# A streaming-encoder layer on eight cores: who issues the weight write-backs of the first block, six bf16 slots, and the first norm and shifted copies on other engines

**Profile.** How to read it: one execution, slowest core, us unless ns; L and a number is a source line. 1 busy time by engine, 2 the same in 40 slices (tenths; PEclk the granted TensorE clock), 3 DMA queues, 4 the chain that set the end, 5 groups by cost and what they waited for, 6 DMA issues and landing times.

```text
span 3235.5 us, 52996 instructions; the slowest of 8 cores (3221.1 to 3235.5 us)
## 1 busy us (share of the span) xinstructions
PE 3011.5 (93%) x16350; PEld 1400.4 (43%) x16350; DVE 1904.1 (59%) x3105; ACT 1451.5 (45%) x2233; POOL 1244.6 (38%) x1318
## 2 busy tenths in 40 slices
PE   4688686899999999999999999999999999999887
PEld 2343232344444444444444444444444444444443
DVE  3443364664677548754577637765576646774485
ACT  4576355454353525445263424534253543634151
POOL 4134123064343533365243634454333643433141
PEclk9899898999999999999999999999999999999999
DMA  9899798855665559555674567554584556654543
GB/s 280 250 320 311 266 312 262 306 189 196 181 168 176 189 186 222 156 189 168 203 206 152 178 206 204 172 167 164 200 224 157 186 196 184 168 176 140 173 134 124
DMA packets 197408, 650.47 MB, mean 201 GB/s; under 512 B 21648, under 2 KB 58512, under 8 KB 184976
## 3 DMA queue, kind: packets, MB, share of 16 engines
q1 hardware_dynamic: 172320, 570.50, 56.4%
q0 software_dynamic: 24816, 76.59, 7.4%
HBM read 528.29 MB, written 85.46 MB: 190 GB/s over the span
## 4 chain that ended last, share of the span: by engine, by line
PE 76%; DMA 10%; ACT 4%; DVE 3%; issue 3%; POOL 2%; SPq 1%; DVEq 0%; ACTq 0%; POOLq 0%
PE PS L459 38%; PE PS L554 11%; PE PS L765 8%; PE PS L678 6%; DMA weights_bf<-WR 4%; PE PS L693 3%; DMA WR<-weights 3%; PE PS L728 3%; PE PS L606 1%; PE PS L587 1%; ACT WR L797 1%; PE PS L602 1%; SPq L1735 1%; DMA WR<-weights_bf 1%; ACT FR L836 1%
## 5 line engine op out<-in xcount | busy, mean ns | idle before, releaser
L459 PE MATMUL PS<-BA,WR 128*128 128x512 bf16 x3328 | 740.9, 382 | 23.8 <-DVE WR L1156 21.9
L459 PE MATMUL PS<-BB,WR 128*128 128x512 bf16 x3072 | 698.8, 383 | 25.4 <-DMA WR<-weights_bf 23.3
L1106 DVE SCALAR_TENSOR_TENSOR FR<-PS,PAR,FR 128x511 f32<-128x511 f32 x704 | 508.6, 746 | 71.8 <-ACT ZHT L1061 36.1
L459 PEld LDWEIGHTS PS<-BA,WR 128*128 128x128 bf16 x3328 | 327.2, 99 | 426.1 <-issue 42.1
L459 PEld LDWEIGHTS PS<-BB,WR 128*128 128x128 bf16 x3072 | 300.2, 99 | 384.3 <-issue 41.9
L554 PE MATMUL PS<-WR,BB 128*128 128x512 bf16 x2048 | 456.3, 382 | 8.9 <-ACT WR L797 6.2
L1512 POOL TENSOR_TENSOR RET<-FR 128x512 bf16<-128x512 f32 x176 | 224.3, 1274 | 486.7 <-ACT FR L1048 486.7
L1058 ACT ACTIVATE FR<-PS,PAR 128x512 f32<-128x512 f32 x352 | 272.9, 777 | 240.9 <-PE PS L459 216.0
L1512 POOL TENSOR_TENSOR RET<-XFS 128x512 bf16<-128x512 f32 x128 | 160.2, 1271 | 498.9 <-DVE XFS L1103 497.3
L554 PEld LDWEIGHTS PS<-WR,BB 128*128 128x128 bf16 x2048 | 200.4, 99 | 250.7 <-issue 20.1
L765 PE MATMUL PS<-WR,RET 128*128 128x512 bf16 x1320 | 289.1, 380 | 13.3 <-DVE ST L1103 7.0
(11 more groups left out here) (152 smaller groups left out, 3848.1 us busy)
## 6 DMA issues: line engine op xcount, KB each, us to landing
WR<-weights_bf SPq DMA_DIRECT2D x651, 512.0 KB, 4.5
weights_bf<-WR SPq DMA_DIRECT2D x95, 512.0 KB, 14.6
WR<-weights SPq DMA_DIRECT2D x26, 1024.0 KB, 13.1
Y<-weights SPq DMA_DIRECT2D x22, 1024.0 KB, 13.8
RET<-weights SPq DMA_DIRECT2D x20, 1024.0 KB, 14.7
RET<-UM SPq DMA_DIRECT2D x128, 135.0 KB, 6.2
XFS<-UM SPq DMA_DIRECT2D x128, 135.0 KB, 6.2
h_kept<-T POOLq DMA_DIRECT2D x32, 512.0 KB, 5.3
```

The costliest lines, as they stand in the source:

```text
L459: ins = pe.matmul(out, lhsT=W[:, kt, cols], rhs=X[:, kt, :], start=kt == 0, stop=kt == 7)
L1106: return dve.scalar_tensor_tensor(out=out, in0=in0, scalar=scalar, in1=in1, op0=op0, op1=op1)
```

**Starting point.**

| | us |
|---|---|
| median of 3 runs (3237.28 to 3367.34) | 3244.05 |
| the profiled execution's own time | 3238.21 |
| its span, slowest core (core 2) | 3235.5 |
| spans of the eight cores | 3221.1 to 3235.5 |
| mean granted clock of TensorE | 0.975 to 0.978 |
| busy in the span: TensorE, VectorE, ScalarE, GpSimd | 3011.5, 1904.1, 1451.5, 1244.6 |

**Reference program.**

```python
h = layer_norm(x, ln0_g, ln0_b)
z = h @ w_in[i]
cv, cg, q, k, v, g, ga, gb = jnp.split(z, SPLIT_IDX, axis=-1)
u = cv * jax.nn.sigmoid(cg)
u = causal_depthwise_conv(u, conv_dw_w[i], conv_dw_b[i])      # width 31
u = jax.nn.silu(layer_norm(u, conv_ln_g[i], conv_ln_b[i]))
y_conv = u @ w_conv_o[i] + b_conv_o[i]
...                                  # rotary on q and k, 4 heads
r = chunk_retention(q, k, v, log_gamma)
r = head_group_norm(r, ret_gn_g[i]).reshape(bsz, seq, RET_V)
y_ret = (jax.nn.silu(g) * r) @ w_ret_o[i]
mix = jax.nn.sigmoid(ga + b_gate[i, 0]) * y_conv + jax.nn.sigmoid(gb + b_gate[i, 1]) * y_ret
h = layer_norm(DEEPNORM_ALPHA * h + mix @ w_out[i], ln1_g[i], ln1_b[i])
a = causal_depthwise_conv(h @ w_ffn_up[i], ffn_dw_w[i], ffn_dw_b[i])   # width 3
a_gate, a_val = jnp.split(a, 2, axis=-1)
f = (jax.nn.silu(a_gate) * a_val) @ w_ffn_down[i]
e = (p[i] @ w_ple[i]) * jax.nn.sigmoid(h @ w_ple_gate[i] + b_ple_gate[i])
h = layer_norm(DEEPNORM_ALPHA * h + f + e, ln2_g[i], ln2_b[i])
```

**Change tried.** The write-backs are no longer issued by SP: ScalarE issues each behind its own cast (`write_back` in its program), and that of a tile cast by VectorE behind ScalarE's next cast. The bf16 ring has six slots from the first chunk on, as no float32 place lies in `WR` any more; three new places are two halves of `T` ("t0", "t1") and the other half of SF ("s2"), and `STAGE` is rewritten. In the up-projection the places are y0 and y1. Casts stand up to two chunks earlier in the programs of ScalarE and VectorE. SP waits for the four tiles of x before it issues the first weight load, and issues 7 loads at the start. The first norm is computed by VectorE: (x - mean) * gain in place, then * 1/sqrt + bias into the bf16 tile, and GpSimd scales and biases the float32 tile afterwards for the store. The 32 shifted copies of the first block are issued by GpSimd behind that. The bf16 copy and the squares of the first block's convolution lie in `T`, so they wait until h is stored, and squares follow each output. `JOBS` and `LATER` would allow a second pass of chunks; `LATER` is empty, so it is one pass in both kernels. `written_back`, `kept_by` and the `again` conditions follow from that and do nothing here. The code of the later blocks gives the same instructions.

```diff
+        TH = T[:].rearrange("p t c -> p (t c)").bitcast(BF16)
+        YBS = [FRB[:, 0:4096].rearrange("p (f t) -> p f t", f=8), TH[:, 0:4096].rearrange("p (f t) -> p f t", f=8)]
+        SQS = [FRB[:, 4096:8192].rearrange("p (f t) -> p f t", f=8), TH[:, 4096:8192].rearrange("p (f t) -> p f t", f=8)]
         REGION = {
-            "w": WR[:, 4:6, :].rearrange("p s c -> p (s c)").bitcast(F32),
+            "t0": T[:, 0:2, :].rearrange("p t c -> p (t c)"), "t1": T[:, 2:4, :].rearrange("p t c -> p (t c)"),
+            "s2": SF[:, 0:2, :, :].rearrange("p h d e -> p (h d e)"),
...
-        STAGE = ("w s y0 y1 r0 r1 w s r0 r1 w s r0 r1 w s r0 f0 f1 r1 w s y0 y1 f0 f1 w y0 y1 f0 f1 w "
-                 "y0 y1 f0 f1 w u f0 f1 w u f0 f1 w u w ra rb w ra rb w ra rb w "
-                 "w y0 y1 w y0 y1 w y0 y1 w y0 y1 w y0 y1 w y0 y1 w y0 y1 w "
-                 "w u ra rb x w u ra rb x w u ra rb x w u").split()
+        STAGE = ("s y0 y1 r0 r1 ra rb s y0 y1 r0 r1 s y0 s2 u r0 r1 s t0 t1 r1 y0 y1 f0 f1 s r1 y0 y1 f0 f1 "
+                 "y0 y1 f0 f1 u f0 f1 u f0 f1 u f0 f1 u ra rb u ra rb ra rb ra rb ra "
+                 "rb ra y0 y1 y0 y1 y0 y1 y0 y1 y0 y1 y0 y1 y0 y1 y0 y1 y0 y1 y0 y1 "
+                 "y0 y1 u ra rb x u ra rb x u ra rb x u ra rb").split()
+        LATER = []
+        JOBS = [(0, i) for i in range(NW)]
...
-                first_pass = len(staged) < NW
-                if first_pass:
-                    s = order.popleft()
...
-                else:
-                    s = (n - staged[-1] - 1) % NSLOT
+                s = n % NSLOT
...
+                act.activation(out=WR[:, wslot[staged[k]], :], in_=stage_of(k), func=AF.Copy).then_inc(act_cast, 1)
+                if k > 0 and by_dve(k - 1):
+                    write_back(k - 1)
+                write_back(k)
+
+            def write_back(k):
...
+                slot = wslot[staged[k]]
+                act.wait_ge(*cast_done(k))
+                act.dma_start(out=wb_d[JOBS[k][1]], in_=WR[:, slot, :]).then_inc(w_kept[slot], 16)
...
             act.preload_act_table_set("silu_and_others")
-            normalise(0, 0, 0)
-            normalise(0, 0, 1)
-            cast(0)
-            normalise(0, 0, 2)
-            normalise(0, 0, 3)
-            cast(1)
-            cast(2)
+            cast(0, 0)
+            cast(0, 1)
+            cast(0, 2)
             for tt in range(4):
                 xt_out(0, tt)
-            cast(3)
+            cast(0, 3)
+            cast(0, 4)
+            cast(0, 5)
             for f in range(8):
                 conv_gate(0, f)
                 if f % 2 == 1:
-                    cast(3 + f)
-                    cast(4 + f)
+                    cast(0, 5 + f)
+                    cast(0, 6 + f)
             rope(0)
             act.wait_ge(c_par, 16)
+            act.wait_ge(*cast_done(13))
             for f in range(8):
                 conv_out(0, f)
...
-                    if b == 0 and j % 2 == 1 and j < 18:
-                        cast(60 + j - 1)
+                    if j % 2 == 1 and j < 16:
+                        cast(b, 62 + j - 1)
                 silu(NJ - 1)
+                cast(b, 78)
+                cast(b, 79)
+                if b == 0:
+                    act.wait_ge(*cast_done(79))
...
+            def x0_gain(tt):
...
+                step(stt(T[:, tt, :], T[:, tt, :], lnc(0, tt, 12), GV[:], ALU.subtract, ALU.mult))
+
+            def x0_cast(tt):
...
+                stt(XB[:, tt, :], T[:, tt, :], lnc(0, tt, 14), BV[:], ALU.mult, ALU.add).then_inc(xb_made, 1)
...
-            for tt in range(2):
+            for tt in range(4):
+                pool.wait_ge(xb_made, tt + 1)
+                step(pool.tensor_scalar(out=T[:, tt, :], in0=T[:, tt, :], scalar1=lnc(0, tt, 14), scalar2=1.0, op0=ALU.mult, op1=ALU.mult))
+                settle()
+                tt2(T[:, tt, :], T[:, tt, :], BV[:], ALU.add).then_inc(h_made, 1)
                 h_store(0, tt)
+            pool.wait_ge(halo_u, 1)
+            pool.wait_ge(*cast_done(6))
+            for k in range(32):
+                if k % 16 == 0:
+                    pool.wait_ge(*P.freed(("cv", 0, 3 + 4 * (k // 16))))
+                half, g, tap = k // 16, k // 4 % 4, k % 4
+                pool.dma_start(out=UR[half][32 * tap:32 * tap + 32, :, g, :],
+                               in_=U[32 * g:32 * g + 32, 4 * half:4 * half + 4, tap:tap + 540]).then_inc(ur0_here[half], 16)
...
+                if k == 15:
+                    sp.wait_ge(u_kept, 1)
+                    for half in range(2):
+                        sp.wait_ge(ur0_here[half], 256)
+                if k in (24, 25):
                     sp.wait_ge(cw_kept, 16)
+                    sp.wait_ge(*P.full(("dw", 0, 7)))
+                if k in (19, 20):
                     sp.wait_ge(*P.full(("e", 0)))
...
-            def write_back(i):
-                s = wslot[staged[i]]
-                sp.wait_ge(*cast_done(i))
-                sp.dma_start(out=wb_d[i], in_=WR[:, s, :]).then_inc(w_kept[s], 16)
...
+            for tt in range(4):
+                sp.wait_ge(x0_here[tt], 16)
-            for i in range(6):
+            for i in range(7):
                 stage_load(i)
...
-                    ahead = sum(1 for k in staged if k < n) + (3 if name[0] in ("cg", "cv") else 1)
+                    ahead = sum(1 for k in staged if k < n) + (2 if name[0] in ("cg", "cv") else 1)
...
-                p = wprev[n]
-                if p is not None:
-                    slot_free(sp, n)
-                else:
-                    sp.wait_ge(*cast_done(NW - 1))
+                slot_free(sp, n)
```

More of the change, by code:

```diff
@@ L396, in build_nc @@
         staged = []
-        order = collections.deque(range(4))
         loads = [0] * NSLOT
@@ L1013, in _ @@
                         xt_out(b + 1, tt)
-                    if b == 0:
-                        for i in range(48, 56):
-                            cast(i)
+                    for i in range(46, 56):
+                        cast(b, i)
                     conv_gate(b + 1, 0)
@@ L1080, in _ @@
                         conv_mean(b + 1)
-                    if i == 3 and b == 0:
-                        cast(82)
-                        cast(83)
-                    if i == 7 and b == 0:
-                        cast(84)
-                        cast(85)
-                        cast(86)
+                    if i == 3:
+                        cast(b, 83)
+                    if i == 7:
+                        for k in range(84, 89):
+                            cast(b, k)
                 if b + 1 < nblk:
@@ L1633, in _ @@
                 rstd(0, 0, tt)
-            for tt in range(2, 4):
-                h_make(0, tt)
             pool.wait_ge(c_par, 16)
```

242 lines of the change are left out of this document (118 added, 124 removed).

**Outcome.** New time over old: 0.9931, so faster.

The changed kernel takes 3222.85 us (median of 5 runs, lowest 3215.02). By it the changed kernel stands to the kernel before as **0.9931** (95% interval 0.9909 to 0.9952): 22 us of 3244, 0.7% less. The same kernel run again (e10, the last experiment) stands at 0.9965 (0.9927 to 1.0003), which is 11 us. So the gain is 11 to 22 us as far as these two measurements tell, and the second alone does not quite show it. The profiled execution took 3220.09 us (span 3218.5, core 1), 17.0 us less in span. My sum had 33 us against the profiled execution: about half of that is seen there, two thirds by the first ratio, one third by the second.

A forecast was written before the change was run, and what follows sets the result against it. Before 630 us DMA was taken as the bound, with 67.6 us of holes to win; later blocks as TensorE-bound. Terms summed to 33 us off the profiled 3238.2, plus 5.8 for the median: 3211 us, range 3165 to 3262.

The forecast's parts named there:

- Budget: Before 630 us: 67.6 us in which the DMA engines have nothing to do, taken as all the change could win.
- 120 to 140 us, +13: Convolution tail: casts ahead of it let five loads and two write-backs more fill the DMA hole, 13 us won of 15.6.
- ScalarE's issues -2: 95 write-back issues moved to ScalarE, mostly covered by its idle time: 2 us lost, bounds 0 and 10.
- Rival B: The holes move: each saved hole returns as a wait for a place one stage later; 3240 us, chance 0.15.
- 360 to 420 us, +14: Around wo: six slots let two second-block chunks come early and 56 to 61 be cast earlier; 14 us won of 21.6.
- 420 to 510 us, -7: Up-projection: two float32 places instead of three make a pair take 11.5 us instead of 10.65; 7 us lost.
- Rival C: Two places throttle the up-projection to about 15.6 us a pair, costing 40 us instead of 7; 3244 us, chance 0.12.
- 510 to 560 us, +10: Behind the last up-projection: six slots fetch the convolution's weights ahead; 10 us won of 16.5.
- After 560, +5: At 629.4 us the 6.22 us wait behind bf16 loads goes, and part of a 3.5 us hole; 5 us won.
- Shifted copies, 0: First block's copies issued by GpSimd, done at 75 us: no effect, bounds 10 lost to 5 won.
- Rival D: Shifted copies starve on the software queue, delaying the convolution's second half; 3256 us, 3345 at worst, chance 0.06.
- Rival A: All holes close and 140 to 360 us runs at 345 GB/s too; 3158 us, chance 0.15.

The follow-up runs named there:

- e3: Changed kernel with all write-backs issued by SP again, slots, places and cast order kept: ratio 0.9976 to the kernel before.
- e5: Kernel before with only the write-backs moved to ScalarE; four slots, old places and order kept: ratio 1.0009 to the kernel before.
- e1: Changed kernel with the first block's gates ahead of the waiting casts and the conv weights stored behind stage load 14: ratio 0.9922 to the kernel before.
- e9: e1 with chunks 21, 22, 24 and 25 in other places and casts 14 and 15 ahead of the silu: ratio 0.9932 to the kernel before.
- e4: Changed kernel with a third float32 place in the up-projection, losing carried state of heads 2 and 3: ratio 0.9916 to the kernel before.
- e2: Changed kernel with the first block's 32 shifted copies issued by SP again, ahead of the conv-weight store: ratio 0.9974 to the kernel before.
- e8: Changed kernel with a third float32 place in the up-projection and all write-backs issued by SP: ratio 0.9947 to the kernel before.
- e7: e1 with SP issuing the write-backs of the up-projection only (chunks 56 to 77): ratio 0.9927 to the kernel before.
- e6: Changed kernel without SP's wait for the four tiles of x ahead of the first weight loads: ratio 0.9957 to the kernel before.

**Why the prediction was right or wrong.**

The time fell in the range, 12 us above the forecast and inside its own range of 3190 to 3235. That says little, since the range of 3165 to 3262 also holds the old time. The sum was 33 us and came out as 17.9 at the second block's head (16.1 in the mean of the cores, 12.2 in e10), so half of it or more has to be explained. In the list, a mean is that of the eight cores.

- **Budget (67.6 us of holes, and nothing else to win): right that the later blocks don't move (2599.7 and 2600.6), too strong otherwise.** On the profiled core the lead of 17.9 us is near the 14 us of holes that closed. In the mean only 6 us of holes closed (60.7 to 54.7), and the head came 16.1 us earlier; e3 had fewer holes than after (44.3) and was later. A share near 1 covered 292 GB/s before and 313 after in 60 to 120 (means), and the sum had no term for a changed rate there. That waits for write-backs are no price by themselves: right, by e5.
- **120 to 140 us, +13; with the start -2, ScalarE's issues -2, the heads +2 and the copies 0, together +11: measured -0.3** at the end of the "wo" product, where TensorE's next wait begins (mean -0.3, e10 -3.7). This is the step that failed. I worked the hole out inside its window: five loads and two write-backs "in it". They did land there (share 0.75, and I had asked for more than 0.7 as proof), but the next loads hang on casts behind the silu, and the hole went on to 170: 15.6 us before, 22.7 after for 120 to 170. Rival B was right for this stage. I had also asked only which loads the casts ahead of the tail allow, and not what stands behind those casts on ScalarE: the last two gates, held until 103.75. e1 removed that and won some 2 to 6 us at the second head, so its price is small; e9 filled most of the hole, and 4.6 us of it arrived at the up-projection (mean). The share of one window was a bad proof: it had to be asked of the window behind it too.
- **360 to 420 us, +14: 9.9** from the end of "wo" to the up-projection (mean 7.4). The mechanism stands: TensorE idle for 7.28 us instead of 11.10 ahead of the first "cg", the second wait for a bf16 load (9.60 us in the chain) gone, and no bf16 load near "wo" in the chain of after. But the share rose to 0.86 only, 8.4 us of 21.6 left. The term was mis-sized: by bytes that could be moved instead of by places that would be free.
- **420 to 510 us, -7: right in size** (-7.6; period 11.44, predicted 11.5; mean -4.2). The cause that I gave, the turn of two places, is the smaller one. With SP's write-backs half the cores keep the old pace on two places (e3), and with ScalarE's no core comes under 10.94 even on three (e4, e5). That the size came out right is in good part luck. Rival C (15.6 us a pair) didn't come.
- **510 to 560 us, +10: right** (9.5, mean 8.1; the convolution follows the last up-projection with no wait, where 11.58 us of chain stood). **After 560, +5: right in size only** (6.4). 5.6 of it came between the convolution's end and the start of the down-projection, and 0.8 behind that, where the 6.22 us that I wanted to win stood; the holes of 560 to 630 grew from 3.5 to 9.8. The last cast began near 613.6, not 595 as I had written; it was 627.
- **The first product** came 4.9 us earlier (7 forecast), and share 0.91 in 0 to 60 left 5.4 us of holes (6.0 before), so the start cost no hole.
- **Shifted copies, 0: wrong by 6 to 10 us** (e2, mean at the head; 14 by the slowest core). My bounds were 10 lost to 5 won. I looked for the price at the convolution's start, where it is indeed a loss (23 us later), and not at SP, where not issuing is the gain. I had GpSimd done with the copies at 75; it was done at 115.5, held by the gates. Rival D came only mildly: the first half's copies were issued 3 us later than before and the convolution waited 18 us longer for their landing. The second half began after 115, which I had set as the sign of D, mainly for another reason, the gates' wait. In e1, where that wait is gone, the copies took 24.6 and 32.5 us, under the 45 us that I had as D's lower case.
- **ScalarE's issues, -2:** each is 0.33 us. Taking the move back costs 5 to 9 us at the head (e3) and making it alone wins nothing (e5). I had let the slots carry all of it, so the pieces were mis-assigned while their sum, with part 4, was partly there.
- **The rule on queues.** The queue alone won nothing (e5, 1.0009), as the Trainium skill has it (DMA: Bandwidth & Descriptors, "Issuing engines are not separate DMA queues"). I carried that sentence over from the move alone to the whole change, and there it doesn't hold: what e2 and e3 undo is worth 6 to 10 and 5 to 9 us at the second head, with not a byte moved less.
- **Rival A** (all holes, 345 GB/s everywhere) is refuted by 324 GB/s at a share of 0.99 in 170 to 360.

Left open: whether it is the second queue or the earlier moment of the write-backs that slows the full DMA, why two places keep the pace on some cores and not on others, what six slots are worth apart from the places, casts and norm that came with them (no run changes the slots alone), whether the wait for x costs anything in the end, and how the terms of the first part add up to nothing.

**What to carry to other kernels.**

A hole in the DMA's time is won only if the places and casts of the next stage are free too: follow the first load behind the hole, then the one behind that, and look at the next window before crediting one. Read a cause off all cores: the slowest core alone made two causes look equal that are not. An issue moved off an in-order queue is worth what it kept waiting there, not its own duration, and it may be worth nothing until the buffers are there to use the freedom. Price such parts together, and test each with the other in place. A cast moved ahead of its landing holds everything behind it on its engine.

**What the runs showed of the hardware.**

- At a DMA share of 1.01 to 1.04 in 420 to 510 us, kernels with the write-backs of that stretch on SP's queue moved 345, 337, 332 and 324 GB/s (before, e8, e3, e7); those with ScalarE's queue beside it 298 to 322 (e9 298, e10 303, e4 309, after 312, e2 316, e5 320, e1 322; e6 304 at 0.98). Over all eight cores the highest with ScalarE's queue is 328 GB/s (after and e5). With SP's alone and three places they moved 325 to 345 (before, e8), and with two places either 311 to 332 or 339 to 349, by core (e3, e7).
- With three queues loaded in 40 to 75 us of the kernel after, SP's two issues of a load at 41.65 took 13.9 us together, where 0.33 each is usual, and the 2 MB store of the conv weights took 49.4 us to land (10.4 before). ScalarE's queue is not all of that: with SP issuing the write-backs (e3) the store took 34.7.
- GpSimd's scaling of a 128 x 1024 float32 tile by two scalars took 1.12 us, its tensor-tensor addition 2.35; I had taken 2.36 for both.
